# A two-layer diffusion step on one core: RMS norms computed by token halves, with the modulation products moved away from them

### Which function is being tuned?

```python
def rms_norm(x, g=None):
    y = x * lax.rsqrt(jnp.mean(x * x, axis=-1, keepdims=True) + NORM_EPS)
    return y * g if g is not None else y

def layer(x, cond, p, ctx):
    mod = (jax.nn.silu(cond) @ p['w_mod'] + p['b_mod'])[:, None, :]
    shift1, scale1, gate1, shift2, scale2, gate2 = jnp.split(mod, 6, axis=-1)
    h = rms_norm(x, p['norm1_g']) * (1 + scale1) + shift1
    out, ctx_out = mixer(h, p, ctx)          # projections, three mixers, w_out
    x = x + gate1 * out
    h2 = rms_norm(x, p['norm2_g']) * (1 + scale2) + shift2
    x = x + gate2 * (jnp.square(jax.nn.relu(h2 @ p['w_ff1'])) @ p['w_ff2'])
    return x, ctx_out
# two layers, then rms_norm(x, final_norm_g)
```

### What was edited?

The norms inside the chain and the last one run on two halves of 320 tokens, the second half of the tokens first. The last two products ahead of a norm go by halves too (`last_two`): both products' first half, then both products' second half, with the first half's mean of squares in between; the first two products behind it (`first_two`) take the first half of all blocks, then the second half. A block's scale moves into VectorE's multiplication and ScalarE writes the high part directly, except that in the second half every other block is still scaled by ScalarE (`by_scale`). At the first norm VectorE multiplies only those blocks ahead of the weight splits. No modulation pair stands next to a norm; the six go elsewhere. Seven gate steps move behind the scan output. The result is stored in 8 transfers of two blocks by half the tokens, in place of 8 of one block by all tokens.

```diff
+HALVES = (1, 0)
+GATE_LAST = 7
+G_LAST = 2 * KT * KT - GATE_LAST
 def mods_after(s):
     l, i = divmod(s, PER)
-    if MIX0 + 3 <= i < MIX0 + (15 if l == 0 else 13):
+    if MIX0 + 3 <= i < MIX0 + 15:
         return 1
-    if i in (OUT0 + KT - 1, PER - 1):
-        return 2 if i < PER - 1 or l == 0 else 0
-    if l == 0 and i in (FF0 + 1, FF0 + 2):
+    if l == 0 and FF0 + 1 <= i < FF0 + 5:
         return 1
-    if l == 0 and FF0 + 2 * KT <= i < FF0 + 7 * KT:
+    if l == 0 and FF0 + 12 <= i < FF0 + 60:
         return int((i - FF0) % 4 == 1)
     return 0
...
+        def by_scale(p, k):
+            return p == 1 and k % 2 == 0
...
# SyncE
-            for k in range(KT):
-                sp.wait_ge(fin_y, k + 1)
-                sp.dma_start(yT[:, k, :], M[:, k, :]).then_inc(y_out, 16)
+            for n in range(KT):
+                ks, cols = slice(n % 4 * 2, n % 4 * 2 + 2), half_cols(HALVES[n // 4])
+                sp.wait_ge(fin_y, 2 * n + 2)
+                sp.dma_start(yT[:, ks, cols], M[:, ks, cols]).then_inc(y_out, 16)
...
# TensorE
+            def last_two(b, o, i, hi, lo):
+                for p, h in enumerate(HALVES):
+                    for j in range(2):
+                        if p == 0:
+                            tile_ready(i + j)
+                            banks_read(o + j)
+                        for k in range(KT):
+                            half_step(o + j, e.layer * PER + i + j, k, h, hi, lo)
+                            if p == 1 and j == 0 and k == 3:
+                                half_mean_square(HALVES[0], 2 * b + 1, 4 * b + 2)
+                        if p == 1:
+                            modulation(i + j)
+            def first_two(o, i, n, behind):
+                for p, h in enumerate(HALVES):
+                    lag = LAG * (p + 1)
+                    for k in range(KT + lag):
+                        if k < KT:
+                            pe.wait_ge(h_ready, e.at(h_ready, 2 * KT * n + KT * p + k + 1))
+                            if p == 0 and k == 0:
+                                tile_ready(i)
+                                banks_read(o)
+                            first_step(o, i, k, h, p)
+                        if k >= lag:
+                            if p == 0 and k == lag:
+                                tile_ready(i + 1)
+                                banks_read(o + 1)
+                            first_step(o + 1, i + 1, k - lag, h, p)
+                        if behind and p == 0 and k == 3:
+                            half_mean_square(HALVES[1], 2 * n, 4 * n)
...
-                    gates(GATE_LEVEL)
+                    gates(GATE_LEVEL if lv < 7 else GATE_LEVEL - GATE_LAST)
...
                 last.then_inc(og_mm, 1)
+                gates(GATE_LAST)
...
# ScalarE
+            def norm_part(n, p, k):
+                cols = half_cols(HALVES[p])
+                for g, gcols in half_groups(HALVES[p]):
+                    shift = modv[:, 3 * n * KT + k, g:g + 1]
+                    if by_scale(p, k):
+                        ins = fn(M[:, k, gcols], M[:, k, gcols], ACT.Identity, bias=shift, scale=aff[:, n, k, g:g + 1])
+                    else:
+                        ins = fn(hh[:, k, gcols], M[:, k, gcols], ACT.Identity, bias=shift)
+                if by_scale(p, k):
                     e.link(ins)
-                    copy(hh[:, k, :], M[:, k, :]).then_inc(h_hi, 1)
+                    ins = copy(hh[:, k, cols], M[:, k, cols])
+                ins.then_inc(h_hi, 1)
+            def norm(n, layer, b, i):
+                act.wait_ge(mod_read, 6 * layer + (2 if n == 0 else 5))
+                for p in range(2):
+                    for k in range(KT):
+                        act.wait_ge(xhat, e.at(xhat, 2 * KT * n + KT * p + k + 1, layer))
+                        norm_part(n, p, k)
+                        if p == 0 and k == 3:
+                            last_square(b, i)
+                        if p == 0 and k == 5:
+                            act.preload_act_table_set(LN)
+                    if p == 0:
+                        half_norm_factor(HALVES[1], 2 * b + 2, e.layer)
...
# VectorE
+            def hat(n, p, k):
+                if by_scale(p, k):
+                    cols = half_cols(HALVES[p])
+                    return tt(M[:, k, cols], x[:, k, cols], R[:, cols], ALU.mult)
+                for g, cols in half_groups(HALVES[p]):
+                    ins = stt(M[:, k, cols], x[:, k, cols], aff[:, n, k, g:g + 1], R[:, cols], ALU.mult, ALU.mult)
+                return ins
+            def norm(n, layer, b, o, i, gate, ahead=2):
+                dve.wait_ge(mod_read, 6 * layer + (2 if n == 0 else 5))
+                for p in range(2):
+                    dve.wait_ge(rstd, e.at(rstd, 2 * b + p + 1))
+                    for k in range(KT + ahead):
+                        if k < KT:
+                            hat(n, p, k).then_inc(xhat, 1)
+                        if k >= ahead:
+                            norm_low(n, layer, p, k - ahead)
+                        if p == 0 and k == 1:
+                            half_sum(b, 1)
+                        if p == 0 and k == 2:
+                            split_next(i)
+                            modulation(i)
+                        if p == 0 and k == 3:
+                            last_add(o + 1, gate)
+                        if p == 0 and k == 6:
+                            split_next(i + 1)
+                            modulation(i + 1)
...
             dve.wait_ge(rstd, 1)
-            for k in range(KT):
-                tt(M[:, k, :], x[:, k, :], R, ALU.mult).then_inc(xhat, 1)
+            for k in range(0, KT, 2):
+                hat(0, 1, k).then_inc(first_hat, 1)
             for s in range(SPLIT):
                 split_lo(s)
             unit_read(1)
+            first_norm()
...
+            half_sum(1, 1)
+            for p, h in enumerate(HALVES):
+                dve.wait_ge(rstd, e.at(rstd, 3 + p))
+                for k in range(KT):
+                    if p == 0 and k == 4:
+                        last_add(PAIRS - 1, 5)
+                    g = vec[:, DEPTH * V_N + k:DEPTH * V_N + k + 1]
+                    cols = half_cols(h)
+                    stt(M[:, k, cols], x[:, k, cols], g, R[:, cols], ALU.mult, ALU.mult).then_inc(fin_y, 1)
```

More of the change, by code:

```diff
@@ L214, in __init__, with at @@
         self.n, self.layer = 0, 0
-    def at(self, sem, n):
+    def at(self, sem, n, layer=None):
         per, start = self.per_layer[id(sem)]
-        return self.layer * per + n + start
+        return (self.layer if layer is None else layer) * per + n + start
     def link(self, ins):
@@ L284, in build @@
         mod_read = sem("mod_read")
[L285 to L291, removed]
+        x_squared = sem("x_squared", 2 * (KT - 2), KT)
+        half_mm = sem("half_mm", 4)
+        half_added = sem("half_added", 4)
+        half_squared = sem("half_squared", 8)
+        sums = sem("sums", 4, 1)
+        meansq = sem("meansq", 4, 1)
+        rstd = sem("rstd", 4, 1)
+        first_hat = sem("first_hat")
+        xhat = sem("xhat", 4 * KT, -KT // 2)
+        h_hi = sem("h_hi", 4 * KT)
+        h_ready = sem("h_ready", 4 * KT)
         lora_sq = sem("lora_sq", 1)
@@ L441, in first_space, with half_cols, half_groups @@
             return H[:, (n - 10) * D:(n - 9) * D]
+        def half_cols(h):
+            return slice(h * HALF, (h + 1) * HALF)
+        def half_groups(h):
+            return ((0, slice(0, CTX)), (1, slice(CTX, HALF))) if h == 0 else ((1, slice(HALF, TOK)),)
+        def by_scale(p, k):
+            return p == 1 and k % 2 == 0
         def unit_bank(u):
@@ L547, in product, with half_step @@
                     k_step(o, e.layer * PER + i, k, hi, lo, k == ks[0], k == ks[-1])
+            def half_step(o, s, k, h, hi, lo):
+                for n, (w, a) in enumerate(((wh, hi), (wh, lo), (wl, hi))):
+                    last = mm(pair(o)[:, h, :], w[:, s % 2, k, :], a[:, k, half_cols(h)],
+                              start=(k == 0 and n == 0), stop=(k == KT - 1 and n == 2))
+                if k == KT - 1:
+                    last.then_inc(mm_done if h == HALVES[1] else half_mm, 1)
@@ new lines, in half_mean_square @@
+            def half_mean_square(h, n, squared):
+                pe.wait_ge(sums, e.at(sums, n))
+                mm(ps[:, 4 + h, 0:HALF], tab(C_ONE), M[:, 0, half_cols(h)], start=True, stop=False)
+                pe.wait_ge(half_squared, e.at(half_squared, squared))
+                mm(ps[:, 4 + h, 0:HALF], tab(C_ONE), M[:, KT - 1, half_cols(h)],
+                   start=False, stop=True).then_inc(meansq, 1)
+            def last_two(b, o, i, hi, lo):
[10 more added lines that the diff above has]
+                            modulation(i + j)
@@ L549, in two_products, with first_step @@
+            def first_step(o, i, k, h, p):
+                s = e.layer * PER + i
```

(170 more changed lines are left out.)

12 lines of the change are left out of this document (7 added, 5 removed).

### Where does the old version spend its time?

One profiled execution on the slowest core, in us unless ns is written; L12 is line 12 of the kernel. 1 busy time (PEld: TensorE's weight loads), 2 busy tenths in 40 slices (PEclk: granted clock), 3 DMA queues, 4 the chain that ended last, 5 costly groups with the idle time before them and its releaser, 6 DMA issues.

```text
span 2170.2 us, 33393 instructions
## 1 busy us (share of the span) xinstructions
PE 2062.0 (95%) x14480; PEld 1890.8 (87%) x14480; DVE 951.7 (44%) x1669; ACT 751.7 (35%) x1362; POOL 22.6 (1%) x45
## 2 busy tenths in 40 slices
PE   5999989999989999999989999999999899999997
PEld 3985688889979999999989766888999799999996
DVE  3245676333453343333443466942344533333334
ACT  5535544222353131322344355342232522222232
POOL 0000000000000000000000000000000000000000
PEclk9999999999999999999999999999999999999998
DMA  8210012453223233233342100125422222222221
GB/s 349 70 49 11 1 35 79 164 187 124 72 88 115 78 107 117 99 99 106 122 140 70 40 1 1 45 57 201 158 80 70 96 78 69 78 70 78 76 78 49
DMA packets 52002, 195.88 MB, mean 90 GB/s; under 512 B 6032, under 2 KB 6096, under 8 KB 51088
## 3 DMA queue, kind: packets, MB, share of 16 engines
q1 hardware_dynamic: 48384, 174.61, 24.1%
q0 software_dynamic: 3472, 19.14, 2.3%
HBM read 187.79 MB, written 5.93 MB: 89 GB/s over the span
## 4 chain that ended last, share of the span: by engine, by line
PE 86%; DVE 7%; ACT 3%; DMA 2%; issue 2%; SPq 0%; DVEq 0%; ACTq 0%
PE ps L533 68%; PE ps L635 3%; PE ps L781 2%; PE ps L644 2%; PE ps L757 2%; DMA w_raw<-in_stream 2%; PE ps L582 2%; PE ps L811 1%; PE ps L786 1%; DVE w_lo_parts L1265 1%; ACT scratch L1113 1%; DVE scratch L1538 1%; DMA scratch<-in_first 1%; PE ps L704 1%; PE ps L886 1%
## 5 line engine op out<-in xcount | busy, mean ns | idle before, releaser
L533 PE MATMUL ps<-h_hi_parts,w_hi_parts 128*128 128x320 f32 x2176 | 507.4, 315 | 18.1 <-DVE h_lo_parts L1265 11.8
L533 PE MATMUL ps<-h_lo_parts,w_hi_parts 128*128 128x320 f32 x2176 | 499.0, 311 | 0.0
L533 PE MATMUL ps<-h_hi_parts,w_lo_parts 128*128 128x320 f32 x2176 | 498.6, 311 | 0.0
L1265 DVE TENSOR_TENSOR w_lo_parts<-w_raw,w_hi_parts 128x512 fp32r<-128x512 f32 x464 | 299.0, 687 | 315.5 <-ACT w_hi_parts L981 314.8
L981 ACT CAST w_hi_parts<-w_raw 128x512 fp32r<-128x512 f32 x464 | 263.7, 617 | 497.8 <-PE ps L533 497.8
L533 PEld LDWEIGHTS ps<-h_hi_parts,w_hi_parts 128*128 128x128 f32 x2176 | 364.0, 189 | 48.6 <-DVE h_lo_parts L1265 20.9
L533 PEld LDWEIGHTS ps<-h_hi_parts,w_lo_parts 128*128 128x128 f32 x2176 | 366.4, 189 | 0.0
L533 PEld LDWEIGHTS ps<-h_lo_parts,w_hi_parts 128*128 128x128 f32 x2176 | 366.3, 189 | 0.0
L533 PE MATMUL ps<-hid_hi_parts,w_hi_parts 128*128 128x320 f32 x1280 | 293.3, 310 | 3.3 <-DVE merged L1580 3.3
L533 PE MATMUL ps<-hid_lo_parts,w_hi_parts 128*128 128x320 f32 x1280 | 292.0, 309 | 0.0
L533 PE MATMUL ps<-hid_hi_parts,w_lo_parts 128*128 128x320 f32 x1280 | 291.9, 309 | 0.0
(11 more groups left out here) (224 smaller groups left out, 1818.2 us busy)
## 6 DMA issues: line engine op xcount, KB each, us to landing
w_raw<-in_stream SPq DMA_DIRECT2D x312, 512.0 KB, 3.6
scratch<-in_first SPq DMA_DIRECT2D x10, 512.0 KB, 14.0
small_weights<-in_small POOLq DMA_DIRECT2D x2, 2048.0 KB, 10.4
h_scratch<-in_first SPq DMA_DIRECT2D x6, 512.0 KB, 16.9
x<-in_xT POOLq DMA_DIRECT2D x2, 1280.0 KB, 11.2
x<-in_xT POOLq DMA_DIRECT2D x8, 320.0 KB, 4.6
x_kept<-x POOLq DMA_DIRECT2D x8, 320.0 KB, 2.5
x<-x_kept POOLq DMA_DIRECT2D x8, 320.0 KB, 4.6
```

What stands on the lines that cost most here:

```text
L533: ins = mm(pair(o)[:, h, :], w[:, s % 2, k, :], a[:, k, h * HALF:(h + 1) * HALF], start=(first and n == 0), stop=(last and n == 2))
L1265: return tt(dst, full, hi.bitcast(F32), ALU.subtract)
```

### How long did it take before?

| | |
|---|---|
| time, median of 3 | 2166.69 us |
| profiled execution | 2172.02 us, span 2170.2 us |
| TensorE busy | 2062.0 us, 95% of the span |
| VectorE, ScalarE busy | 951.7 us (44%), 751.7 us (35%) |
| DMA | 195.88 MB, mean 90 GB/s |
| chain of waits that ended last | TensorE 86%, VectorE 7%, ScalarE 3%, DMA 2% |
| one product of 48 matmuls within a stage | 7.03 us |

### Faster or slower?

Run time stayed within half a per cent, down by 0.34%.

The changed kernel takes 2160.47 us (median of 12 runs, 2158.52 to 2165.43) against 2168.2 us before (median of 12): a ratio of 0.9966, with a 95% interval of 0.9956 to 0.9977. That is about 7.4 us, where 16 to 18 were forecast. The profiled execution took 2161.29 us with a span of 2159.5; the one of before, 2172.02, lay 3.8 us above the median of its kernel, so the two traces differ by 10.7 us and the medians by 7.7.

The account below looks back on a forecast made before the run. The prediction took TensorE, busy for 95% of the span, to set the end, and summed 12 - 7.5 + 4.5 + 5 + 2 = 16 us gained. It forecast 2150 us, range 2139 to 2161.

Parts of the forecast that it names:

- then VectorE sets the pace: Inner norms: with the gap nearly gone, VectorE's sixteen half-width blocks at about 0.49 us per operation need some 20 us.
- 12 us for three norms: Inner norms: about 24 us instead of 28 from the last product's end to the next pair's end, 12 us gained.
- 4 to 5 us in which TensorE stands for the second tile: Inner norms: the second product's weights, split only after the sixth block, make TensorE stand another 4 to 5 us.
- perhaps less gain: Inner norms: the gain may shrink if TensorE's clock falls while it stands for the second product's weights; no size given.
- The first norm: First norm: TensorE's start moves from 43.65 to about 39.5, a gain of 4.5 us.
- The end: Behind the last product: halved operations and scalings done early shorten the 19 us there by 5.
- The moved pairs: Six modulation pairs leave the gaps, each costing 1.07 us and sometimes a wait for tiles: 7.5 us lost.
- waits for tiles in the new places: Moved modulation pairs: now and then a wait for their tiles, counted within the 7.5 us cost.
- The gate work behind the scan output: Behind the scan output: gate work fills part of TensorE's 5.5 us wait, gaining 2 us.
- The strongest counter-case: Six moved pairs each wait 5.3 us for tiles, costing 38 us against 23.5 gained: 2181 us; slower given 0.05.

### Why the prediction had the direction right and twice the size

**The main cause.** The change made the kernel 0.34% faster (ratio 0.9966), about 7.4 us. Three parts away from the inner norms, the norms in the middle of each layer and between the layers, bring 14.1 us as read from the two traces: 4.8 at the first norm, 5.4 at the end and 3.9 behind the scan output. Moving the six modulation pairs out of the gaps costs 8.4 us (5.0 to 12.1), measured by moving them alone in the kernel before (2175.05 us). The three inner norms by halves, the largest part of the change, bring only some 2 to 3 us: 3.2 by the traces, with the pairs still counted in the gaps of before, and 7.4 - 14.1 + 8.4 = 1.7 by what is left over. So the norms and the pairs that had to leave them lost time together, and the whole gain comes from the other three parts. The gap behind the last product did go, from 11.1 us to about 1, but nearly the same time came back as waits in the two products behind it.

**Where it came back.** The last two products ahead of a norm run interleaved by halves, so both hold their weight buffers to the end, and the next two tiles can only be split while VectorE is busy with the norm. TensorE waits 1.89 to 2.35 us for the second tile, and its granted clock is at the lower level of 1.2 GHz behind that wait (0.50 over 5.4 us at the first layer's inner norm). There the clock fell during the wait; at the other two norms it had fallen before, behind short waits of 0.2 to 1.1 us. The second half's mean of squares, which stands three blocks further on in TensorE's order, is held back by both. The root of the second half then comes late, and VectorE, which should set the pace, stands idle for 4.8 to 5.5 us. With the first tile's weights used for both products in the first half, so that TensorE need not wait for the second, the kernel takes 2149.4 us, 11.1 us less, and the second half's root comes 10.3 us sooner over three norms, with VectorE's work unchanged. Filling the wait with 14 matmuls that nobody needs held the clock at 1.00 and gave 2154.4 us: 6.1 us came back though the tile was as late as ever.

**The step that failed.** It is "then VectorE sets the pace". The prediction counted 24 us from the end of the last product to the end of the next pair, for 28 before, hence 12 us for three norms; measured were 27.2, 26.6 and 26.8, for 27.9, 27.9 and 28.0. The 24 were some 20 us of VectorE's work on sixteen half-width blocks and 4 to 5 us in which TensorE stands for the second tile. VectorE's work was sized well: 11.1 us for the first half and 9.2 for the second. But between the halves VectorE stood for 5.49, 4.76 and 5.01 us, waiting for a root that had queued behind TensorE's matmuls. TensorE's own stand was 1.89 to 2.35 us, half of what was given (its tile is split behind the seventh block, not the sixth); the clock, left at "perhaps less gain", and the root's place in TensorE's order made more of it. That the two together came near the 4 to 5 us is luck. Left out altogether was TensorE's end: it needs 3.1 us behind VectorE's last block, of which only 1.7 are won by VectorE's start ahead of the last product's end. With the wait for the second tile gone the three stretches are 23.2, 23.7 and 25.1 us, about the 24 that the prediction had counted with the wait in it.

**The other steps.** The first norm was put at 4.5 us and gave 4.8 by the two traces, in which its mean took equally long; in traces where that mean was faster the same change is worth 2.6 to 3.1. The end was put at 5 (5.4). The moved pairs were put at 7.5 us and cost 8.4: 6.4 are their own work; the rest lies within the interval, and a part of it in the trace is a clock that stays low for longer behind the emptied gap (14.88 us for the first product behind it, 14.20 before), where the prediction had put waits for tiles in the new places. Those waits stayed small, 4.1 us for all pairs; of the 16.2 before, 11.6 had stood in the norms' gaps. The gate work behind the scan output was put at 2 us and gave 3.9 by the two traces, 2.5 against the trace with the pairs moved alone; the mean's matmuls behind the shorter wait took 2.39 us in every trace, behind the long one between 2.42 and 3.85, as the clock was higher or lower. The strongest counter-case, pairs that each wait 5.3 us, did not come about: the longest such wait after is 1.3 us, and the 5.3 of before stood in a norm's gap.

**The order can be mended in part.** With the second tile split behind the third block in place of the seventh, ahead of the last addition, the kernel takes 2155.8 us, 4.7 us less than the changed kernel and half of what was expected: the early split delays VectorE's own low parts and the clock still falls (0.80 on the mean over 6.3 us).

### What carries over to other kernels?

When a gap is filled by interleaving, ask which buffers are now held longer and what must be made ready in the same stretch: here two weight tiles had to be split just when the splitting engine had the norm to do. Price a short wait by what queues behind it in the same engine's order, not by its own length: about 2 us of waiting delayed the second half's root by 2.9 to 4.0 us. Where such a wait can't be removed, matmuls without use in it gave back 6.1 us of 2160.

### What did the runs show of the hardware?

At the inner norms of the changed kernel TensorE's granted clock fell though no wait there was longer than 2.35 us. At the first layer's inner norm, over 5.60 us with waits of 0.21, 0.80 and 2.35 us, behind one of 1.08, in which TensorE was busy for 2.10 us, it went from 1.00 to the half level, and 5.40 us that were busy throughout then ran at 0.50. At the other two norms it fell sooner, behind waits of 1.1, 0.2 and 0.8 us: the next matmul, at 1104.89 and at 1684.64, took 0.64 and 0.63 us, where the one at 614.53 at the first layer's norm, behind the same waits, took 0.41. With the wait for the second tile gone it held at two of the norms and fell at the third, behind the same three waits. With 14 more matmuls in the longest wait (4.15 of 5.44 us busy) it stayed at 1.00 at all three. The Trainium skill, in "TensorE: Matmul & The Clock Gate", section "Terms", puts the penalty at the time spent at the lower rate times one less the ratio; half of 5.40 us makes an estimate of 2.7 us for the first layer's norm. The trace with the filler has the second root 2.2 us sooner there, so it agrees in size, and the trace decides.

A norm by halves pays ScalarE's table load twice, since each half's root needs a logarithm and then an exponential: both loads ahead of a root take 1.28 us, as did the one of the whole norm, and so does the load that brings the logarithm back (616.02 and 633.39), while the operations beside them shrank from 0.79 and 0.74 us to 0.53 and 0.47. The Trainium skill, in "ScalarE: Activation LUTs", section "What ACT_TABLE_LOAD costs", gives about 1283 ns for every set, and the trace agrees with 1.28 us; the about 1380 ns of drain that it adds to a switch stand in no row here, as the exponential starts 0.02 us behind the load.
